# Where a weight unit is split, and the order of the tail around a norm, in a forgetting-attention kernel on eight cores

**Profile.** One profiled execution on the slowest core, in us unless ns is written; L12 is line 12 of the kernel. 1 busy time (PEld: TensorE's weight loads), 2 busy tenths in 40 slices (PEclk: granted clock), 3 DMA queues, 4 the chain that ended last, 5 costly groups with the idle time before them and its releaser, 6 DMA issues.

```text
span 301.5 us, 4202 instructions; the slowest of 8 cores (299.1 to 301.5 us)
## 1 busy us (share of the span) xinstructions
PE 290.0 (96%) x1646; PEld 251.8 (84%) x1646; DVE 157.2 (52%) x229; ACT 147.7 (49%) x222; POOL 140.9 (47%) x74
## 2 busy tenths in 40 slices
PE   8699999999999999999999999999999999996995
PEld 8599999999999987887887878787887878784774
DVE  1385222354910564845556464743656354659873
ACT  2483723845211675723727344361735336495571
POOL 1000000092303063745393957839194756999450
PEclk9999999999999999999999999999999999999899
DMA  7999396116455169704433161234424433599401
GB/s 177 303 309 330 112 273 215 54 52 221 136 158 196 70 208 300 226 34 139 141 139 139 33 219 30 84 129 139 142 70 87 132 133 138 198 294 245 189 2 71
DMA packets 17238, 47.21 MB, mean 157 GB/s; under 512 B 1841, under 2 KB 5809, under 8 KB 17218
## 3 DMA queue, kind: packets, MB, share of 16 engines
q1 hardware_dynamic: 16786, 46.68, 49.2%
q10 hardware_dynamic: 432, 0.27, 0.5%
HBM read 46.34 MB, written 0.59 MB: 156 GB/s over the span
## 4 chain that ended last, share of the span: by engine, by line
PE 82%; DMA 7%; DVE 4%; ACT 2%; POOL 2%; issue 1%; SPq 1%; DVEq 0%; ACTq 0%
PE ps L615 39%; PE ps L547 29%; PE ps L659 4%; PE ps L675 4%; PE ps L644 4%; DMA v<-x_t 3%; DMA wraw<-w_units 2%; DMA xh<-w_units 2%; PE ps L683 1%; DVE v L1036 1%; DVE rstd_b_split L854 1%; POOL pt L492 1%; POOL vs L492 1%; DVE kt__split L960 1%; ACT lp L818 1%
## 5 line engine op out<-in xcount | busy, mean ns | idle before, releaser
L615 PE MATMUL ps<-xh_split,wsp_split 128*128 128x512 f32 x224 | 79.3, 410 | 0.0
L615 PEld LDWEIGHTS ps<-xh_split,wsp_split 128*128 128x128 f32 x224 | 42.2, 188 | 9.2 <-issue 0.4
L547 PE MATMUL ps<-wsp_split,xh_split 128*128 128x336 f32 (+2 forms) x192 | 45.5, 322 | 2.6 <-DVE xl_split L871 2.6
L615 PE MATMUL ps<-xl_split,wsp_split 128*128 128x512 f32 x112 | 44.0, 393 | 0.0
L517 POOL TENSOR_TENSOR cb<-cb,mask_sb 128x1024 f32<-128x1024 f32 x16 | 42.1, 2654 | 0.0
L492 POOL TENSOR_TENSOR pt<-wraw,pt 128x768 fp32r<-128x768 f32 (+1 forms) x2 | 6.0, 3002 | 67.2 <-ACT pt L711 67.2
L547 PEld LDWEIGHTS ps<-wsp_split,xh_split 128*128 128x128 f32 x192 | 33.1, 188 | 3.5 <-DVE xl_split L871 3.1
L492 POOL TENSOR_TENSOR wsp_split<-wsp,wsp_split 128x1024 fp32r<-128x1024 f32 x8 | 19.0, 2375 | 32.3 <-ACT wsp_split L711 32.3
L818 ACT ACTIVATE lp<-lp,nmax 128x1024 f32<-128x1024 f32 x16 | 18.4, 1152 | 25.5 <-DVE nmax L980 24.9
L547 PE MATMUL ps<-wsp_split,xl_split 128*128 128x336 f32 (+2 forms) x96 | 30.8, 320 | 0.0
L972 DVE TENSOR_TENSOR kt__split<-kw,kt__split 128x512 fp32r<-128x512 f32 x16 | 21.1, 1320 | 12.8 <-ACT kt__split L804 12.8
(11 more groups left out here) (183 smaller groups left out, 590.1 us busy)
## 6 DMA issues: line engine op xcount, KB each, us to landing
cb<-scratch SPq DMA_DIRECT2D x16, 512.0 KB, 4.0
wraw<-w_units SPq DMA_DIRECT2D x14, 512.0 KB, 6.5
wsp<-w_units SPq DMA_DIRECT2D x8, 512.0 KB, 3.6
v<-x_t SPq DMA_DIRECT2D x7, 512.0 KB, 12.1
lp<-x_n SPq DMA_DIRECT2D x4, 512.0 KB, 7.6
cb<-x_n SPq DMA_DIRECT2D x4, 512.0 KB, 9.2
xh<-w_units SPq DMA_DIRECT2D x4, 512.0 KB, 8.4
xl<-w_units SPq DMA_DIRECT2D x4, 512.0 KB, 15.4
```

Source lines behind the costliest of these rows:

```text
L547: m = mm(ps[:, t, 0:w], (xh, xl)[S_HALF[e]][:, k, t * P:(t + 1) * P], w_split(u, M_HALF[e])[:, k % 2 * w:(k % 2 + 1) * w], start=(k == 0 a ...
L615: i = mm(to, lhs, rhs, start=(first and e == 0 and kind != "G"), stop=(last and e == MMS - 1))
```

**Old kernel.**

| what | value |
| --- | --- |
| time, median of 3 runs | 303.64 us |
| time of the profiled execution | 303.27 us |
| span of its slowest core | 301.5 us |
| spans of the 8 cores | 299.1 to 301.5 us |
| TensorE (PE) matmuls busy | 290.0 us, 96% |
| VectorE (DVE) busy | 157.2 us, 52% |
| ScalarE (ACT) busy | 147.7 us, 49% |
| GpSimd (POOL) busy | 140.9 us, 47% |
| chain that ended last | PE 82%, DMA 7%, DVE 4%, ACT 2%, POOL 2% |

**Reference program.**

```python
def fox_mixer(h, w_in, b_f, w_out):
    q, k, v, z, fl = split(h @ w_in)
    cum = cumsum(log_sigmoid(fl + b_f))
    logits = where(kpos <= qpos, q @ k.T * scale + cum[q] - cum[k], NEG_INF)
    o = softmax(logits) @ v
    return (o * silu(z)) @ w_out

def layer(x, p):
    y = fox_mixer(rmsnorm(x, ln_pre), ...)
    x = x + rmsnorm(y, ln_post)
    gate = sigmoid(x @ ple_w_gate + ple_b_gate)
    return x + (p @ ple_w_proj) * gate
```

**Patch.** The unit ("E", 0, 0) moves ahead of the last two Y units in the list of units; it lands in the columns of heads 12 and 13 of the value buffer and is split in the seventh pair, its low part by GpSimd instead of VectorE. The rows x1, yg and work move from the value buffer to `rstd_b`, `sz` and `lp`. In the pairs before the seventh the early units are loaded after the bias rows of the next pair, and all are split in the middle of the pair. In the tail the input's and the bias row's splits move, and so do the splits of the G units and the write of the second half of yg. Which engine takes the low part changes for Y (1, 1) and G (0, 3), now VectorE's.

```diff
-            ("K", 6, 0), ("Y", 0, 2), ("K", 7, 0), ("Y", 1, 0), ("Y", 1, 1), ("Y", 1, 2), ("Y", 0, 3), ("Y", 1, 3), ("E", 0, 0)]
+            ("K", 6, 0), ("Y", 0, 2), ("K", 7, 0), ("Y", 1, 0), ("Y", 1, 1), ("Y", 1, 2), ("E", 0, 0), ("Y", 0, 3), ("Y", 1, 3)]
...
-SPLIT_AT += ["A", "B", "xqt", "A", "w01", "B", "vc0", "A", "B", "vc1", "A", "vc2", "B", "kt0", "A", "x0", "er"]
+SPLIT_AT += ["A", "B", "xqt", "A", "w01", "B", "vc0", "A", "B", "vc1", "A", "vc2", "B", "kt0", "wv", "A", "x0"]
...
-          or (kind, n, i) in (("E", 0, 0), ("G", 1, 2), ("G", 1, 3)) for u, (kind, n, i) in enumerate(UNITS)]
+          or (kind, n, i) in (("Y", 1, 1), ("G", 0, 3), ("G", 1, 2), ("G", 1, 3)) for u, (kind, n, i) in enumerate(UNITS)]
...
-    early = ([("E", 1, 0)], [("Y", 0, 0)], [("Y", 0, 1)], [], [("Y", 0, 2)], [],
-             [("Y", 1, 0), ("Y", 1, 1), ("Y", 1, 2)])
+    early = ([("E", 1, 0)], [("Y", 0, 0)], [("Y", 0, 1)], [], [("Y", 0, 2)], [("Y", 1, 0)],
+             [("Y", 1, 1), ("Y", 1, 2), ("E", 0, 0)])
     for pr in range(PAIRS - 1):
         h0, h1 = 2 * pr, 2 * pr + 1
-        units = ([("K", pr + 2, 0)] if pr + 2 < PAIRS else []) + early[pr]
-        load(*units)
+        last = pr == PAIRS - 2
+        keys = [] if last else [("K", pr + 2, 0)]
+        load(*keys, *(early[pr] if last else []))
...
         out += [("reduce", pr, 1), ("exp", pr, 1), ("bias", pr + 1)]
+        load(*([] if last else early[pr]))
         fill(4)
...
-        split(*units[:2])
+        split(*keys, *early[pr])
...
-        split(*units[2:])
...
-    load(("Y", 0, 3), ("Y", 1, 3), ("E", 0, 0))
+    load(("Y", 0, 3), ("Y", 1, 3))
...
-    out += [("weigh", h0), ("fold", h0), ("weigh", h1), ("fold", h1)]
-    out += [("hi", UNIT["E", 0, 0]), ("p_hi",)]
+    out += [("p_split",), ("bias_hi",)]
+    out += [("weigh", h0), ("fold", h0), ("p_lo",), ("weigh", h1), ("fold", h1)]
     split(("G", 0, 0), ("G", 0, 1))
     fill(1)
     out += [("o_sum", h0), ("gate", h0), ("o_sum", h1), ("gate", h1)]
-    out += [("p_lo",), ("lo", UNIT["E", 0, 0]), ("root_table",)]
     fill(2)
-    out += [("gate_turn", pr), ("gate_split", pr)]
-    split(("G", 0, 2))
-    out += [("bias_split",)]
+    out += [("gate_turn", pr), ("gate_split", pr), ("root_table",), ("hi", UNIT["G", 0, 2]), ("bias_lo",)]
...
-    out += [("x1_sum", 0), ("x1_turn", 0), ("x1_sum", 1), ("x1_turn", 1), ("lo", UNIT["G", 0, 3])]
+    out += [("x1_sum", 0), ("x1_turn", 0), ("x1_sum", 1), ("x1_turn", 1), ("lo", UNIT["G", 0, 2])]
     out += [("gate_bias", n) for n in range(len(FINISH))]
-    for q in range(QUARTERS):
-        out += [("x1_split", q)]
...
+    out += [("x1_split", 0), ("x1_sum", 2), ("group", "G", 0, 0), ("x1_turn", 2), ("x1_split", 1), ("x1_sum", 3), ("group", "G", 0, 1)]
+    split(("G", 1, 0))
+    out += [("x1_split", 2), ("x1_turn", 3), ("group", "G", 0, 2), ("group", "G", 0, 3)]
+    out += [("lo", UNIT["G", 0, 3]), ("hi", UNIT["G", 1, 1]), ("x1_split", 3)]
+    out += [("group", "G", 0, k) for k in range(4, KT)] + [("lo", UNIT["G", 1, 1])]
+    split(("G", 1, 2), ("G", 1, 3))
...
-        x1, yg, work = v[:, 2], v[:, 3], v[:, 4]
+        x1, yg, work = rstd_b, sz, lp[:, 1]
...
-                elif SPLIT_AT[u] == "er":
+                elif SPLIT_AT[u] == "wv":
                     sp.wait_ge(*lo_done(FIRST_K))
-                    sp.wait_ge(k_whole, 2 * PAIRS)
+                    sp.wait_ge(vs_lo, HEADS - 2)
...
-                    if a[0] == UNIT["G", 0, KK - 1]:
-                        pool.wait_ge(x1_set, 2)
+                    if a[0] == UNIT["G", 1, 0]:
+                        pool.wait_ge(x1_set, QUARTERS)
...
                     ts(mean, ycol[:, 0:1], ycol[:, 1:2], EPS, ALU.add, ALU.add).then_inc(ycol_dve, 1)
-                    stt(out=yg[:, half(1)], in0=ps[:, Y_BANK[1]], scalar=-0.5, in1=g_post_b[:, half(1)],
-                        op0=ALU.mult, op1=ALU.mult).then_inc(y_scaled, 1)
-
                     dve.wait_ge(ycol_act, 1)
...
                     if n == 0:
                         dve.wait_ge(xq_last_in, 16)
+                    if n == 2:
+                        stt(out=yg[:, half(1)], in0=ps[:, Y_BANK[1]], scalar=-0.5, in1=g_post_b[:, half(1)],
+                            op0=ALU.mult, op1=ALU.mult).then_inc(y_scaled, 1)
```

More of the change, by code:

```diff
@@ L240, in build @@
         qt = sb("qt", [P, 2, PAIRS, P], F32R)
-        cb = sb("cb", [P, 2, T], F32)
         mask_sb = sb("mask_sb", [P, T], F32)
@@ L244, in build @@
         sz = sb("sz", [P, D], F32)
+        rstd_b = sb("rstd_b", [P, T], F32)
         kw = sb("kw", [P, HALF], F32)
@@ L275, in build @@
         lp, lp_w = shared("lp", [P, 2, T])
-        rstd_b, rstd_w = shared("rstd_b", [P, T])
+        cb, cb_w = shared("cb", [P, 2, T])
         ps = ctx.enter_context(nc.psum_tensor("ps", [P, 8, HALF], F32))
@@ L296, in build @@
         split_place |= {f"vc{n}": (v_cols(2 * n), v_cols(2 * n + 1)) for n in range(3)}
-        split_place |= {"w01": (wraw_w[:, 0], wraw_w[:, 1]), "er": (wraw_w[:, 2], rstd_w[:])}
+        split_place |= {"w01": (wraw_w[:, 0], wraw_w[:, 1]), "wv": (wraw_w[:, 2].rearrange("p (t n) -> p t n", t=TT), v_cols(6))}
         place_raw = {f"x{k}": (xh_raw, xl_raw)[k // 4][:, k % 4 * 2 + 1] for k in range(KT)}
         place_raw |= {"xqt": xqt_raw[:, 1].rearrange("p k q -> p (k q)"), "A": wsp_raw[:, 0, 1], "B": wsp_raw[:, 1, 1],
-                      "kt0": kt_raw[:, 0, 1], "w01": wraw[:, 1], "er": rstd_b[:]}
+                      "kt0": kt_raw[:, 0, 1], "w01": wraw[:, 1], "wv": v[:, :, 6 * P:7 * P]}
         place_raw |= {f"vc{n}": v[:, :, (2 * n + 1) * P:(2 * n + 2) * P] for n in range(3)}
@@ L318, in build @@
         p_raw, p_sp = kw[:, 0:PLE], kt_[:, 1, :, 0:PLE].rearrange("p s (k n) -> p s k n", k=PK)
-        x1, yg, work = v[:, 2], v[:, 3], v[:, 4]
+        x1, yg, work = rstd_b, sz, lp[:, 1]
         xq_last, g_post_b, b_row = mask_sb, cb[:, 1], cb[0:1, 0]
-        b_sp = (lp_w[0:1, 0], lp_w[0:1, 1])
+        b_sp = (lp_w[0:1, 0], cb_w[0:1, 0])
         x_in = [sem(f"x_in{k}") for k in range(KT)]
@@ L346, in build @@
             "vs_hi", "vs_lo", "pv_done", "folded", "rinv_set", "o_summed", "oz_set", "oz_turned", "oz_hi", "oz_lo"))
-        (b_hi, b_lo) = map(sem, ("b_hi", "b_lo"))
+        (ones_set, b_hi, b_lo) = map(sem, ("ones_set", "b_hi", "b_lo"))
         (y_ready, y_squared, y_scaled, ycol_dve, ycol_act, x1_set, x1_turned, x1_hi, x1_lo, ple_ready, g_ready, g_sig,
@@ L606, in group @@
                     elif kind == "E":
-                        lhs, rhs = p_sp[:, s, k], w_split(u, m)[:, half(h)]
+                        lhs, rhs = p_sp[:, s, k], w_cols(u, m, h * HALF, HALF)
                     else:
@@ L689, in _ @@
                     n = a[0]
+                    pe.wait_ge(ones_set, 1)
                     pe.wait_ge(b_lo, 1)
                     pe.wait_ge(*((oz_set, HEADS), (pt_lo, HEADS - 1), (y_scaled, 1))[n])
+                    if n == 2:
+                        pe.wait_ge(y_squared, 1)
                     part = FINISH[n]
@@ L698, in _ @@
                     pe.wait_ge(*((oz_lo, PAIRS), (oz_lo, PAIRS), (y_scaled, 2), (x1_lo, 1))[n])
+                    if n == 2:
+                        pe.wait_ge(y_squared, 2)
                     for i in range(2):
@@ L721, in _ @@
             load_table(ACT.Sqrt)
+            A(ones_r[:], ones[0:1], ACT.Copy).then_inc(ones_set, 1)
             act.wait_ge(g_pre_in, 16)
@@ L791, in _ @@
                     A(sz[:, half(n)], ps[:, Z_BANK[n]], ACT.Sigmoid, scale=col[:, 2, TT:TT + 1]).then_inc(z_sig, 1)
-                elif what == "p_hi":
+                elif what == "p_split":
                     act.wait_ge(p_in, 16)
@@ L795, in _ @@
                     A(p_sp[:, 0].rearrange("p k n -> p (k n)"), p_raw, ACT.Copy).then_inc(p_hi, 1)
-                elif what == "bias_split":
+                elif what == "bias_hi":
                     act.wait_ge(b_in, 16)
                     act.wait_ge(turned, HEADS)
-                    A(ones_r[:], ones[0:1], ACT.Copy).then_inc(b_hi, 1)
                     A(b_sp[0], b_row, ACT.Copy).then_inc(b_hi, 1)
@@ L954, in _ @@
                         op0=ALU.mult, op1=ALU.mult).then_inc(z_gated, 1)
-                elif what == "bias_split":
-                    dve.wait_ge(b_hi, 2)
+                elif what == "bias_lo":
+                    dve.wait_ge(b_hi, 1)
                     tt(b_sp[1], b_row, f32(b_sp[0]), ALU.subtract).then_inc(b_lo, 1)
```

**Predicted.** The prediction took TensorE to bound the tail, with one wait after the eight pairs. Gains of 2.9, about 1.3 and 0.44 us made 4.6 us; less 0.4 and 0.5 us left 3.7 us, hence 299.9 us, range 298.0 to 302.4.

**Effect.** The kernel now needs 3.1% more time.

The change made the kernel slower. It took 313.29 us (median of four runs, 312.30 to 313.69) against 303.74 us for the kernel before (four runs too, the three above and one more), a ratio of 1.0314 with a 95% interval of 1.0274 to 1.0353. (Ranges and ratios from here on leave out runs in which a disturbed die made the whole chip slower, with and without the change.) The cores now differ among themselves: 301.0 to 311.9 us in one execution, where the kernel before had 299.1 to 301.5.

What follows compares the result with a forecast made beforehand.

Steps and rivals of the forecast that it cites:

- The late loads: In the pairs: early units reach ScalarE and GpSimd some 2 us later, slack roughly absorbs it; 0.5 us subtracted.
- 2 us in each of four pairs and 307 us: Way to a time not faster: units land 2 us later still, probabilities and masks held up; slower by over 2%: 0.04.
- TensorE's wait of 2.9 us for these rows: Tail, last output projection block: two low parts leave VectorE's queue, which gives back 2.9 us of TensorE's waiting.
- 0.44 us to be won before the third turn of the residual: Tail: writing the norm's second half later and keeping GpSimd away from VectorE should remove this 0.44 us wait.
- 0.4 us to be lost to the bias row's low part: Tail: the bias row's low part ends about when the norm wants VectorE; 0.4 us subtracted.
- The slow matmuls: Tail, after TensorE's wait: groups of three matmuls took 1.55 and 1.48 us instead of 0.86; about 1.3 us given back.

**Why the prediction was wrong.**

The main cause of the slowdown is that the early weight units are loaded behind the next pair's bias rows. With the loads alone put back at the head of their pair, the changed kernel took 306.0 us instead of 313.3; with nothing but that move, made for four units, the kernel before took 310.6 to 313.4 us instead of about 304.

- **The late loads.** The prediction saw them and took off 0.5 us, because the units would come "some 2 us later, which their slack roughly absorbs". This step failed: the first unit came some 12 us later, and the slowest core lost 9.0 us in the pairs (the cores lost 3.1 to 9.0 us). The prediction put the loads behind the bias rows "of the same pair". They stand behind those of the next pair, and SyncE issues the second of these only when VectorE has reduced the logits of this pair's second head. So the first unit's load was issued 4.5 us behind its pair's first logits, where it had been 2.6 us ahead of them, and it landed 8.05 us after its issue, where it had taken 3.3. (The prediction went by landings of 5.3 to 6.8 us; the five units took 6.4 to 8.1 us.) The slack was 7.0 us, and ScalarE waited 4.8 us. It meets such a wait in program order, ahead of the second head's probabilities, for about 4 us each time. GpSimd adds the two masks to the bias rows behind it, the second mask is late for VectorE's reduction of the second head, and that reduction is what SyncE waits for before it issues the next rows and units. So the delay comes back with every such unit. There are five, not four, and on the slowest core each costs 1.8 us on average (9.0 / 5). The way in which the prediction said the time could end on the other side, 2 us in each of four pairs and 307 us, was this mechanism at a smaller size; the time that came, slower by over 2%, had been given a chance of 0.04.

- **The queue on VectorE before the last gated rows.** The prediction had TensorE's wait of 2.9 us for these rows go, because the input's and the embedding unit's low parts would leave VectorE's queue. They left it: the first takes 0.41 us in place of 1.91, and the second is gone. The wait was not given back whole, because the prediction left out another queue, ScalarE's. The change put the bias row's high part ahead of the G units' and the gated rows' splits, and that row was still on its way behind the weights of the tail; ScalarE stood 3.1 us, and TensorE 1.0 us on the slowest core (4.9 us on another, nothing on two). In a kernel with the early loads put back and one GpSimd subtraction held until half of the residual was set, TensorE's wait was 1.1 us; with that row issued from ScalarE's own queue as well, it was 0.3 us (core 0 of both).

- **The norm.** The prediction counted 0.44 us to be won before the third turn of the residual and 0.4 us to be lost to the bias row's low part. The first was won, and the second is not seen: behind that low part VectorE still waited 0.7 us for ScalarE. But before the first turn TensorE waited 2.7 us, which the prediction did not have. GpSimd's G subtractions, late because ScalarE splits the G units behind its wait for the bias row, ran into the norm, and a VectorE operation on one column waited for the end of one of them: 2.26 us instead of 0.16. With the loads put back and that subtraction held, the operation took 0.16 us, TensorE's wait 0.65 us, and the kernel 303.4 to 304.3 us in seven of eight runs, which is the time before; without the hold it took 306.0 us. The slow matmuls came back behind the new wait: TensorE's granted clock averaged 0.52 from 292 to 299 us. Over the tail that makes an estimated 3.4 us, where the kernel before lost 1.8.

- **What the tail's rearrangement is worth.** With the loads, the held subtraction and the bias row's queue all set right, the kernel takes 301.3 to 303.7 us, a ratio of 0.9953 (0.9923 to 0.9982): about 1.4 us, where the prediction had summed 4.6, less 0.4. From the last logits to TensorE's last matmul that kernel takes 32.9 to 33.8 us on the eight cores, where the kernel before took 35.6 to 36.1. TensorE keeps 0.9 to 2.0 us of waits there (3.0 to 3.6 before). The slow matmuls that the prediction counted as given back (1.3 us) went on four cores, with a granted clock of 1.00, and stayed on the other four, with 0.95 as before. Cores 0 and 7 had the same longest wait of 0.7 us, one with the slow stretch and one without, so these rows do not tell what decides it. Behind the last matmul the kernel now needs 4.0 to 4.7 us instead of 3.6 to 4.1.

**What to carry to other kernels.**

Before a load is moved behind another, read what the issue of that other load waits for, and count from there to the landing: here it was some 12 us later and not 2. Then find the engine that meets the landing in program order and follow what it does next around the loop, back to the load's own issue: a delay on such a circle is paid again on every turn. A small piece that leaves one engine's queue is no gain until it is clear whose landing stands in front of it in the next queue. And an engine that is off the critical path can still hold the critical one: keep large GpSimd subtractions out of a chain of tiny VectorE operations.

**What the runs showed of the hardware.**

A VectorE operation on one column of 128 values took 2.26 us beside a GpSimd subtraction and ended within 0.01 us of it, in the changed kernel (290.26 and 290.25 us) and with the loads put back (282.69 and 282.68); when that subtraction was held back, the operation took 0.16 us. The page "SBUF — State Buffer" of the Trainium skill, section "SBUF: two separate sides", has a rule for this: a VectorE operation with two SBUF inputs and a GpSimd operation that reads SBUF need the same pair of ports; the one that starts first holds it for its whole instruction, and the other blocks. These runs agree: the operation that was held up reads two columns, and the RECIPROCAL of one column ahead of it took 0.16 us beside the same row of subtractions (core 7 of the changed kernel, 287.50 us).

The bias row, 4 KB, took 7.5 us from issue to use on SyncE's queue behind the tail's weights, and 5.8 us from ScalarE's queue (core 0 of both kernels; over the eight cores 6.8 to 7.8 us and 4.9 to 6.2 us). The page "DMA: Bandwidth & Descriptors" of the Trainium skill, section "Issuing engines are not separate DMA queues", expects only the issuing time to be saved, which is usually small; the 1.7 us here are more than the 0.3 to 0.5 us of the issues in the trace, though the two kernels also issue the row at different points of the weights' stream.
